# Norm factors multiplied into the resident weights, and plain-copy evictions of two transposes on ScalarE

## What was changed

The factors of `norm_mix` are multiplied once into the rows of the resident `w_in` by VectorE (one of eight blocks of 128x1792 in each of units 62 to 65 and 70 to 73), and those of the two output norms into `w_out` by GpSimd (two blocks of 128x1024 in each of units 93 to 96). The evictions to `hTm` and `cT` become copies without factors, done by ScalarE at the same stages. The eight loads of `w_in` are issued every second unit from unit 50 (to 64), formerly every third (to 71). The waits follow the new writers.

```diff
+WIN_GAIN_AT = (62, 63, 64, 65, 70, 71, 72, 73)
+WOUT_GAIN_AT = (93, 94, 95, 96)
...
         def q_proj(gt):
-            e.wait_ge(S["v_hTm"], gt + 1)
-            e.wait_ge(S["d_win"], 128)
+            e.wait_ge(S["a_hTm"], gt + 1)
...
         def kv_proj(gt):
...
-                e.wait_ge(S["d_win"], 128)
+                e.wait_ge(S["v_win"], 8)
...
         def out_proj(gt):
-            e.wait_ge(S["v_cT"], gt)
-            e.wait_ge(S["d_wout"], 128)
+            e.wait_ge(S["a_cT"], gt)
+            e.wait_ge(S["p_wout"], 8)
...
+        def h_evac(gt):                                  # ScalarE
+            e.wait_ge(S["pe_ntm"], gt + 1)
+            if gt >= 1:
+                e.wait_ge(S["pe_kv"], gt)
+            if gt >= 2:
+                e.wait_ge(S["pe_gv"], gt - 1)
+            e.activation(out=hTm[:, :, :], in_=bank_bf(3).rearrange("p (k q) -> p k q", k=KC),
+                         func=AF.Copy).then_inc(S["a_hTm"], 1)
+
+        def c_evac(gt):                                  # ScalarE
+            e.wait_ge(S["pe_cT"], gt)
+            if gt >= 2:
+                e.wait_ge(S["pe_op"], gt - 1)
+            e.activation(out=cT[:, :, :], in_=bank_bf(3).rearrange("p (k q) -> p k q", k=KC),
+                         func=AF.Copy).then_inc(S["a_cT"], 1)
...
         def mix_after(gt, st):                           # ScalarE
-            if st == 3:
+            if st == 1:
+                h_evac(gt)
+            elif st == 3:
                 v_evac(gt)
...
+            elif st == 15 + late(gt):
+                c_evac(gt)
...
-        def mix_gain(gt):                                # VectorE
...
-            e.tensor_tensor(out=hTm[:, :, :], in0=bank_bf(3).rearrange("p (k q) -> p k q", k=KC),
-                            in1=gfm[:, 1, :].unsqueeze(2).broadcast_to([P, KC, 128]), op=ALU.mult).then_inc(S["v_hTm"], 1)
+        def w_in_gain(k):
+            e.wait_ge(S["d_win0"] if k < 4 else S["d_win1"], 64)
+            e.tensor_scalar(out=w_in(k, 0, DIN), in0=w_in(k, 0, DIN), scalar1=gfm[:, 1, k:k + 1], scalar2=None,
+                            op0=ALU.mult).then_inc(S["v_win"], 1)
...
-        def c_gain(gt):                                  # VectorE
...
-            e.tensor_tensor(out=cT[:, :, :], in0=bank_bf(3).rearrange("p (k q) -> p k q", k=KC),
-                            in1=gfm[:, 3, :].unsqueeze(2).broadcast_to([P, KC, 128]), op=ALU.mult).then_inc(S["v_cT"], 1)
...
+            if u in WIN_GAIN_AT:                         # VectorE, at the end of the unit
+                w_in_gain(WIN_GAIN_AT.index(u))
...
+        def w_out_gain(k):                               # GpSimd
+            e.wait_ge(S["d_wout"], 128)
+            e.tensor_scalar(out=w_out(k, 0, DM), in0=w_out(k, 0, DM), scalar1=gfm[:, 3, k:k + 1], scalar2=None,
+                            op0=ALU.mult).then_inc(S["p_wout"], 1)
...
-            if FIRST_WIN <= u < FIRST_WIN + 24 and (u - FIRST_WIN) % 3 == 0:
-                load_w_in((u - FIRST_WIN) // 3)
+            if FIRST_WIN <= u < FIRST_WIN + 16 and u % 2 == 0:
+                load_w_in((u - FIRST_WIN) // 2)
...
+            if u in WOUT_GAIN_AT:
+                for k in range(2):
+                    w_out_gain(2 * WOUT_GAIN_AT.index(u) + k)
```

More of the change, by code:

```diff
@@ L208 @@
 SEM_NAMES = (
-    "d_c0 d_c1 d_gfin d_ck d_cv d_scr d_ld d_gu0 d_gu1 d_gu2 d_wd0 d_wd1 d_win d_wout d_rope0 d_rope1 d_st0 d_st1 d_st2 "
+    "d_c0 d_c1 d_gfin d_ck d_cv d_scr d_ld d_gu0 d_gu1 d_gu2 d_wd0 d_wd1 d_win0 d_win1 d_wout v_win p_wout d_rope0 d_rope1 d_st0 d_st1 d_st2 "
     "d_keep0 d_keep1 d_keep2 d_okv d_okv2 d_og d_oc v_half v_setup a_esink pe_bs a_bsamp pe_ws v_wsamp v_ckb a_vaugc pe_ktc a_ktc "
@@ L212 @@
     "pe_g pe_u a_th v_gs v_hid pe_dn v_dres "
-    "v_msx p_rx a_xsm pe_ntm v_hTm pe_q pe_kv pe_uz pe_gv a_vaug a_vro v_ropeA v_ropeR v_qkr v_kdup v_kro "
+    "v_msx p_rx a_xsm pe_ntm a_hTm pe_q pe_kv pe_uz pe_gv a_vaug a_vro v_ropeA v_ropeR v_qkr v_kdup v_kro "
     "pe_qkT a_kT a_qT a_squ v_inu a_thu v_u a_sqgv v_ingv a_thgv v_gv v_msgv p_rgv v_gvn v_gvo "
     "pe_sc a_exp p_mask pe_pv v_den v_rec v_ya pe_gm v_yg1 v_yg2 v_msya p_rya v_msyg p_ryg a_yan a_ygn "
-    "pe_cT v_cT pe_op v_x2 pe_ssc a_sexp v_smask pe_spv a_soT"
+    "pe_cT a_cT pe_op v_x2 pe_ssc a_sexp v_smask pe_spv a_soT"
 ).split()
@@ L414, in mix_transpose @@
                 if gt % GT == 0:
-                    e.wait_ge(S["v_cT"], gt - 1)
+                    e.wait_ge(S["a_cT"], gt - 1)
                 elif gt >= 3:
-                    e.wait_ge(S["v_cT"], gt - 2)
+                    e.wait_ge(S["a_cT"], gt - 2)
             for kc in range(KC):
@@ L543, in gmlp @@
             if gt % GT < GT - 1:
-                e.wait_ge(S["v_hTm"], gt + 2)
+                e.wait_ge(S["a_hTm"], gt + 2)
             if gt >= 2:
-                e.wait_ge(S["v_cT"], gt - 1)
+                e.wait_ge(S["a_cT"], gt - 1)
             for h in range(8):
@@ L944, in mix_mean @@
             mean_of(gt % 2, DM, EPS).then_inc(S["v_msx"], 1)
-        def mix_gain(gt):
[L947 to L951, removed]
-            e.tensor_tensor(out=hTm[:, :, :], in0=bank_bf(3).rearrange("p (k q) -> p k q", k=KC),
-                            in1=gfm[:, 1, :].unsqueeze(2).broadcast_to([P, KC, 128]), op=ALU.mult).then_inc(S["v_hTm"], 1)
+        def w_in_gain(k):
+            e.wait_ge(S["d_win0"] if k < 4 else S["d_win1"], 64)
+            e.tensor_scalar(out=w_in(k, 0, DIN), in0=w_in(k, 0, DIN), scalar1=gfm[:, 1, k:k + 1], scalar2=None,
+                            op0=ALU.mult).then_inc(S["v_win"], 1)
         def rotary(gt):
@@ L1072, in y_means @@
             mean_of(4, 512, EPS).then_inc(S["v_msyg"], 1)
-        def c_gain(gt):
-            e.wait_ge(S["pe_cT"], gt)
-            if gt >= 2:
-                e.wait_ge(S["pe_op"], gt - 1)
-            e.tensor_tensor(out=cT[:, :, :], in0=bank_bf(3).rearrange("p (k q) -> p k q", k=KC),
-                            in1=gfm[:, 3, :].unsqueeze(2).broadcast_to([P, KC, 128]), op=ALU.mult).then_inc(S["v_cT"], 1)
         def mix_residual(gt):
@@ L1113, in mix_after @@
                 yg_make(gt)
-            if st == 1:
-                mix_gain(gt)
-            elif st == 3:
+            if st == 3:
                 rotary(gt)
@@ L1121, in mix_after @@
                 attn_out(gt)
-            elif st == 15 + late(gt):
-                c_gain(gt)
             elif st == 16 + late(gt):
@@ L1261, in load_w_in @@
                 e.wait_ge(S["v_setup"], 1)
-            e.dma_start(out=w_in(k, 0, DIN), in_=win_d[k, :, :]).then_inc(S["d_win"], 16)
+            e.dma_start(out=w_in(k, 0, DIN), in_=win_d[k, :, :]).then_inc(S["d_win0"] if k < 4 else S["d_win1"], 16)
         def load_w_out(k):
             e.dma_start(out=w_out(k, 0, DM), in_=wout_d[k, :, :]).then_inc(S["d_wout"], 16)
+        def w_out_gain(k):
+            e.wait_ge(S["d_wout"], 128)
+            e.tensor_scalar(out=w_out(k, 0, DM), in0=w_out(k, 0, DM), scalar1=gfm[:, 3, k:k + 1], scalar2=None,
+                            op0=ALU.mult).then_inc(S["p_wout"], 1)
         load_gu(0)
```

## The computation

```python
def _rmsnorm(x, g):
    y = x * lax.rsqrt(jnp.mean(x * x, axis=-1, keepdims=True) + EPS)
    return y * g

x = _ffn_half(x, norm_ffn1, ffn1_gate, ffn1_up, ffn1_down)      # x + 0.5 * SwiGLU(rmsnorm(x))
z = _rmsnorm(x, norm_mix) @ w_in                                # 1024 -> 1792: q | k | v | u | gv
ya = sliding_window_attention(rope(q), rope(k), v, sinks)       # window 128
yg = gelu(u) * (tril(W_s) @ _rmsnorm(gelu(gv), g_v) + b)        # chunks of 128
x = x + concat(_rmsnorm(ya, norm_attn_out), _rmsnorm(yg, norm_gmlp_out)) @ w_out
x = _ffn_half(x, norm_ffn2, ffn2_gate, ffn2_up, ffn2_down)
y = _rmsnorm(x, norm_final)
```

## The kernel as it stood

| | before |
|---|---|
| median of 3 runs | 1301.9 us (1298.1 to 1309.46) |
| profiled execution's own time | 1303.12 us |
| its span on the slowest core (core 3) | 1301.6 us |
| spans of the 8 cores | 1287.8 to 1301.6 us |
| mean granted TensorE clock of the cores | 0.986 to 0.994 |
| busy: TensorE | 1240.8 us (95%) |
| busy: VectorE | 684.0 us (53%) |
| busy: ScalarE | 377.1 us (29%) |
| busy: GpSimd | 291.7 us (22%) |

### One profiled run, no edit

The page is one execution under the profiler, slowest core; times in us unless marked ns, Lnnn a source line. Parts: engine busy times, 40 slices in busy tenths (PEclk is TensorE's granted clock), DMA queues, the critical chain, the costliest instruction groups (busy, mean ns, idle before and its releaser), DMA issues.

```text
span 1301.6 us, 24182 instructions; the slowest of 8 cores (1287.8 to 1301.6 us)
## 1 busy us (share of the span) xinstructions
PE 1240.8 (95%) x8221; PEld 710.2 (55%) x8221; DVE 684.0 (53%) x1276; ACT 377.1 (29%) x760; POOL 291.7 (22%) x433
## 2 busy tenths in 40 slices
PE   3998899989999999999999899999999999999997
PEld 2554555545555556646655546655555555565663
DVE  4443345435566756656667334555655665743344
ACT  2111230224344315434443101313433433310112
POOL 2110122112333313223333101113223211411102
PEclk9999899989999999999999999999999999999998
DMA  7797999994344345434548756747832571574652
GB/s 177 105 163 159 182 178 171 179 195 78 53 85 81 53 82 112 78 54 75 94 129 191 208 94 101 160 71 149 183 78 46 85 159 50 131 184 76 107 88 97
DMA packets 50206, 154.28 MB, mean 119 GB/s; under 512 B 6088, under 2 KB 9032, under 8 KB 49800
## 3 DMA queue, kind: packets, MB, share of 16 engines
q0 software_dynamic: 35136, 109.59, 50.2%
q1 hardware_dynamic: 14664, 42.97, 9.8%
q10 hardware_dynamic: 288, 0.18, 0.0%
HBM read 228.14 MB, written 24.65 MB: 194 GB/s over the span
## 4 chain that ended last, share of the span: by engine, by line
PE 83%; DMA 7%; DVE 5%; issue 4%; ACT 1%; DVEq 0%; POOL 0%; ACTq 0%; SPq 0%; POOLq 0%
PE ps L383 43%; PE ps L402 24%; PE ps L425 7%; PE ps L574 5%; DMA gus<-wgu 3%; DMA gus<-keep 2%; DMA wds<-wd 1%; PE ps L370 1%; DMA xres<-xin 1%; DVE th L921 1%; PE ps L477 1%; PE ps L419 1%; PE ps L564 1%; DVE qkr L990 1%; DVE yg L1060 1%
## 5 line engine op out<-in xcount | busy, mean ns | idle before, releaser
L383 PE MATMUL ps<-hT,gus 128*128 128x384 bf16 (+1 forms) x4224 | 684.9, 321 | 28.3 <-DMA gus<-wgu 11.7
L383 PEld LDWEIGHTS ps<-hT,gus 128*128 128x128 bf16 x4224 | 412.2, 99 | 279.0 <-issue 51.3
L402 PE MATMUL ps<-wds,hid 128*128 128x512 bf16 (+1 forms) x1540 | 347.5, 380 | 3.6 <-DMA wds<-wd 3.5
L686 ACT ACTIVATE th<-ps 128x384 f32<-128x384 f32 (+1 forms) x264 | 125.0, 474 | 608.1 <-PE ps L383 603.3
L921 DVE SCALAR_TENSOR_TENSOR th<-th,ps 128x384 f32<-128x384 f32 (+1 forms) x264 | 140.2, 531 | 266.5 <-ACT th L686 266.1
L402 PEld LDWEIGHTS ps<-wds,hid 128*128 128x128 bf16 (+1 forms) x1540 | 149.2, 99 | 176.3 <-issue 10.6
L1222 POOL TENSOR_TENSOR stat<-stat,mhalf 128x1 f32<-128x1 f32 x121 | 81.0, 673 | 451.3 <-DVE stat L877 444.3
L939 DVE SCALAR_TENSOR_TENSOR xres<-ps,xres 128x512 f32<-128x512 f32 x140 | 96.5, 690 | 151.8 <-PE ps L402 151.2
L925 DVE TENSOR_TENSOR hid<-ps,th 128x384 bf16<-128x384 f32 (+1 forms) x264 | 141.5, 536 | 45.3 <-PE ps L383 31.6
L1211 POOL DMA_DIRECT2D gus<-wgu x110 | 60.6, 551 | 383.3 <-PE ps L383 346.1
L425 PE MATMUL ps<-wreg,hTm 128*128 128x512 bf16 (+1 forms) x552 | 115.2, 352 | 0.0
(11 more groups left out here) (104 smaller groups left out, 611.2 us busy)
## 6 DMA issues: line engine op xcount, KB each, us to landing
gus<-wgu POOLq DMA_DIRECT2D x110, 512.0 KB, 7.1
wds<-wd POOLq DMA_DIRECT2D x72, 384.0 KB, 7.5
keep<-gus SPq DMA_DIRECT2D x22, 512.0 KB, 8.5
gus<-keep POOLq DMA_DIRECT2D x22, 512.0 KB, 4.8
xres<-xin SPq DMA_DIRECT2D x18, 512.0 KB, 12.3
yout<-xres SPq DMA_DIRECT2D x17, 512.0 KB, 4.5
wds<-wd POOLq DMA_DIRECT2D x24, 256.0 KB, 7.4
wreg<-win POOLq DMA_DIRECT2D x8, 448.0 KB, 10.8
```

The costliest lines, as they stand in the source:

```text
L383: i = e.matmul(ps[:, b, 0:w], lhsT=gus[q % 3][:, half + kc * 128: half + (kc + 1) * 128], rhs=hT[:, kc, st:st + w], start=(kc == 0), stop= ...
L402: i = e.matmul(ps[0:cols, b, :], lhsT=hid[:, c, j * P:j * P + cols], rhs=wds[m][:, c, :], start=(c == 0), stop=(c == HC - 1))
L686: e.activation(out=th[n % 2][:, 0:w], in_=ps[:, RING_NO["g", n] % 3, 0:w], func=AF.Tanh, scale=0.5).then_inc(S["a_th"], 1)
```

## Forecast, written ahead of the run

The prediction took TensorE to bound the kernel in the mixing stage. It summed 1301.9 - 1 (evictions) - 2 (earlier loads) + 1 (GpSimd scalings) to about 1300 us and took 1299.5 us, range 1291 to 1309.

## Measured

New time over old: 1.0035, so close to no change.

The changed kernel takes 1308.58 us (median of 20 runs) against 1303.95 us for the kernel before in the same series: 1.0035 times, 95% interval 1.0021 to 1.0048, about 4.6 us (0.35%) slower. A few runs with a die at a lower clock are left out of the ratio.

What follows compares the result with a forecast made beforehand.

Steps and rivals of the forecast that it cites:

- that just fits: Before the first output projection: eight GpSimd w_out scalings, 10 to 20 us together, fit between last landing and projection; charged 1 us.
- The strongest way to slower: First output projection held by late GpSimd scalings over 2.5 us each, VectorE by w_in landings; 5 to 13 us TensorE idle, 1310 us.
- 43 us of VectorE work buy 1 us: Mixing stage: moving 35 evictions off VectorE recovers only 1 us of TensorE's 6.7 us wait for the product on th.
- 2 us of the hole close by the earlier w_in loads: 220 to 300 us, DMA fully busy: w_in loads ending 7 units earlier close perhaps 2 us of TensorE's 7.8 us hole.
- The VectorE scalings of w_in: Eight added scalings, estimated 1 to 2 us each, in units where VectorE idles half the time; no charge in the sum.

## Looking back

### Why the prediction was wrong

The prediction was no measurable change, about 1 to 2 us faster in the middle (1299.5 us, range 1291 to 1309). Measured: 1308.58 us, 4.6 us slower than before. That lies just inside the range and within the 1% that got the chance of 87%, but on the other side: the direction was wrong. The main cause is one wait: TensorE stood for 5.7 us at the first output projection until GpSimd had finished the eight scalings of `w_out`, and then ran the projection's 16 matmuls in 6.42 us instead of 3.62. The sum fell on that one term.

- **The term that failed: 1 us for eight GpSimd scalings of w_out, "that just fits".** In the trace they cost about 8.5 us of TensorE's time on the slowest core (8.3 us in the mean of the eight); the timed runs below put them at 7.3 to 7.7 us. The sum took 1.3 to 2.5 us for one, from a two-input product of 512 columns at 1,268 ns; measured is 2.84 us for 1024 columns with one tensor input. Eight make 22.6 us. The window was also too wide: it was counted from the last landing of w_out near 305 us to the projection at 328 us, but GpSimd runs its program in order and first did the attention masks, until 307.0 us, and it kept two small powers (1.08 us) and a load issue (0.63 us) between the scalings. So 24.4 us of work stood in 18.9 us between 307.0 and the moment when TensorE was ready for the projection, 325.9 us: TensorE waited 5.7 us on every core, once. The trace of the kernel before could have told: there the masks end at 308.8 us and the projection starts at 327.4 us, 18.6 us, of which 1.7 us are powers and a load issue. The 17 us left are less than the prediction's own upper bound of 20 us.
- **The term that was missing: the clock after the wait.** The 16 matmuls of the projection took 6.42 us instead of 3.62, since the granted clock had gone to 1.2 GHz in the idle time; 2.8 us. 5.7 + 2.8 = 8.5 us.
- **The runs that show it.** With the eight scalings on VectorE, where one takes 478 ns, the kernel took 1299.4 us (0.9979 times the kernel before, interval 0.9962 to 0.9997): 7.3 us less than the changed kernel. With only the last two of the eight on VectorE, so that the other six ended 0.7 us before TensorE got there, it took 1299.6 us (0.9967 times, 0.9953 to 0.9982), though three quarters of GpSimd's scaling were still there. With GpSimd's scaling put alone into the kernel before it took 1310.0 us (1.0059 times, 1.0038 to 1.0079), 7.7 us more. The rest of the change gives back 2.7 us of the 7.3, which leaves the 4.6 us measured; where those 2.7 us come from isn't shown.
- **"The strongest way to slower" named the right operation and partly the wrong reason.** It asked for over 2.5 us a scaling, which came true at 2.84. It also asked for a late start behind the w_out loads, for weight loads held up in GpSimd's queue, and for VectorE standing on a landing of w_in. GpSimd waited for no load there; the weight loads behind the sixth and the eighth scaling were issued 5.5 and 7.1 us later than before (core 0 in both kernels), but TensorE waited for none in that stretch; and VectorE had no idle time before its scalings. The case was priced at 1310 us, 0.6% slower, close to what came (1308.58 us), but the sum carried only 1 us for it.
- **"43 us of VectorE work buy 1 us": no more than that was found.** VectorE's busy time fell from 684 to 648 us. The kernel with the evictions on ScalarE and every scaling on VectorE took 0.9979 times the kernel before, the kernel before with nothing but the early loads 0.9984 times: the 43 us taken from VectorE, of which 9 us of new scalings come back, made no difference that can be told. Nor did plain copies on VectorE (1298.8 us) against plain copies on ScalarE (1299.4 us). TensorE's wait for VectorE's product on th, 6.7 us before, was 7.2 us after.
- **"2 us of the hole close by the earlier w_in loads" is supported, not shown.** The loads alone gave 0.9984 times (0.9968 to 1.0000), 2.1 us in the middle of an interval that reaches no change.
- **The VectorE scalings of w_in cost nothing that could be seen, as assumed.** They took 677 ns each, 5.4 us in all, less than the 1 to 2 us estimated for one, and no wait of TensorE goes back to them.

### What to carry to other kernels

One-time work that is moved off a per-tile path gets a deadline of its own: find the first consumer, take from the trace when the engine is really free before it (all that stands in its queue counts, not only the arrival of the data), and compare with the sum of the work at the upper bound of its price. If that sum fills most of the gap, expect a stall, and add the matmuls that follow it at half clock. Here the bottleneck engine hardly waited for the engine that was relieved, so the relief was worth nothing that could be measured, and a one-time cost that did land on the bottleneck decided the sign.

### What the runs showed of the hardware

- GpSimd needs 2,840 ns for a one-input scaling of 128x1024 bf16 (2.8 ns a column), more per column than for a two-input product of 128x512 (1,268 ns, 2.5 ns a column, in the kernel before, 1,170 ns in the changed one). VectorE does the same scaling in 478 ns, a factor of 5.9. Beside a GpSimd scaling, one of VectorE's two took 1,098 to 1,117 ns on each of the eight cores, the other 473 to 476 ns.
- The Trainium skill, page "GPSIMD Engine Reference", section 4.1 Engine selection, calls one-input operations on GpSimd "roughly line-rate". This case's trace doesn't agree, and the measurement decides: the one-input scaling takes 2,840 ns, more per column than the two-input product.
- VectorE's one-input operations are much cheaper than the eviction with factors: 1,224 ns for the product out of PSUM, 681 to 691 ns for the plain copy out of PSUM, 478 ns for the scaling within on-chip memory, all 128x1024 bf16. ScalarE's plain copy takes 1,021 to 1,029 ns.
- The Trainium skill, page "VectorE: DVE Perf Modes", section "The perf-mode tier table", ranks them the same way: one-input bf16 operations in SBUF fastest, any PSUM operand at most the second tier. The three durations agree with that order.
- GpSimd's two-input product of 128x512 got cheaper as VectorE did less of the evictions: 1,268 to 1,270 ns in the kernels in which VectorE multiplies factors into an eviction, 1,254 ns with both evictions as plain copies on VectorE, 1,167 to 1,175 ns with both on ScalarE. Why isn't shown.
- With a single wait of 5.7 us the granted clock fell from 1.00 to 0.50 (1.2 GHz), and the 16 matmuls behind it took 5.79 to 6.55 us on the eight cores, 2.2 to 2.9 us more than the 3.62 us at full clock.
